# Order of the low-half products and of the joint between mixer and branches in a hybrid decoder step

## What was changed

In a projection the eight products with `wlo` come behind the sixteen with `whi`, and TensorE waits for the high half at the block's start and for the low half only ahead of the eight; the same holds for the branch steps but the first two. In the joint the gates' sigmoids become tanh(x/2), run in the last group ahead of the square for its norm; the factor (1 + tanh)/2 is put into the merges, which add 1, and into the residual sum, which takes 0.5. The six pieces of `br_hi` are made in the order 2, 3, 0, 1, 4, 5, the Ln and Exp of the last norm between them, and of `br_lo` in the order 2, 0, 1, 3, 4, 5, with the last norm between the third and the fourth. The Ln reads its sum from PSUM without a copy.

```diff
@@ -342,6 +342,7 @@
         BACK = [bank[1], bank[5], bank[6], bank[7]]
         BR = UP = [(bP[0], bP[1]), (bY[0], bY[1])]
         BR_LO = [0, 4, 5, 1, 2, 3]
+        HI_ORDER, LO_ORDER = [2, 3, 0, 1, 4, 5], [2, 0, 1, 3, 4, 5]
 
         def rv(o, n, pat=None, **kw):
             w = rt[:, o:o + n]
@@ -862,13 +863,17 @@
                 if not last:
                     evac(g, 10)
                 ch.tell(act_f(gl[:], gl[:], ACT.Gelu_apprx_tanh), gelu_ready, 1)
-                ch(act_f(cv[1][:, 0:1], cv[1][:, 1:2], ACT.Silu))
+                if last:
+                    act_f(ga[:], ga[:], ACT.Tanh, scale=0.5).then_inc(gates_ready, 1)
+                    act_f(gb[:], gb[:], ACT.Tanh, scale=0.5).then_inc(gates_ready, 1)
+                else:
+                    ch(act_f(cv[1][:, 0:1], cv[1][:, 1:2], ACT.Silu))
                 act.wait_ge(y_done.sem, y_done.at(g, 1))
                 ch.tell(act_f(tw[:, :, 0:T], yb[:, ds(2 * g, 2), :], ACT.Square), sq_ready, 1)
                 if not last:
                     evac(g, 11)
-                act.wait_ge(CB_ready.sem, CB_ready.at(g, 2))
-                ch.tell(act_f(rsg, bCB[:, 0:T], ACT.Copy), CB_free, 1)
+                    act.wait_ge(CB_ready.sem, CB_ready.at(g, 2))
+                    ch.tell(act_f(rsg, bCB[:, 0:T], ACT.Copy), CB_free, 1)
 
             evac(0, 0)
             evac(0, 1)
@@ -880,18 +885,23 @@
             ch.peel(G - 1)
             group(G - 1, False, True)
             ch.leave(G)
-            ch(act_f(rsg, rsg, ACT.Ln, bias=EPS, scale=1.0 / 256))
-            root(G)
-
-
-            act_f(ga[:], ga[:], ACT.Sigmoid).then_inc(gates_ready, 1)
-
-            act.wait_ge(lru_tail.sem, lru_tail.at(G - 1, 2))
-            for t in range(6):
+
+            def high_half(t):
                 src = ya[:, 4 * t:4 * t + 4, :] if t < 2 else yb[:, 4 * t - 8:4 * t - 4, :]
                 act_f(br_hi[:, 4 * t:4 * t + 4, :], src, ACT.Copy).then_inc(br_large.sem, 1)
+
             act.sem_inc(b_large.sem, 6 + 2)
-            act_f(gb[:], gb[:], ACT.Sigmoid).then_inc(gates_ready, 1)
+            for t in HI_ORDER[0:2]:
+                high_half(t)
+            act.wait_ge(lru_tail.sem, lru_tail.at(G - 1, 1))
+            for t in HI_ORDER[2:4]:
+                high_half(t)
+            act.wait_ge(CB_ready.sem, CB_ready.at(G - 1, 2))
+            ch(act_f(rsg, bCB[:, 0:T], ACT.Ln, bias=EPS, scale=1.0 / 256))
+            root(G)
+            high_half(HI_ORDER[4])
+            act.wait_ge(lru_tail.sem, lru_tail.at(G - 1, 2))
+            high_half(HI_ORDER[5])
 
             def branch_large(i, s, slot):
                 act.wait_ge(landed[slot], i * 16 + 16 * (2 * G * (slot < 5) + (s + 2) // 6 + 1))
@@ -1255,18 +1265,23 @@
                 group(g, False, False)
             ch.peel(G - 1)
             group(G - 1, False, True)
+            dve.sem_inc(b_small.sem, 6 + 2)
+            dve.sem_inc(br_done.sem, 2)
+
+            def low_half(t):
+                y = (ya[:, 4 * t:4 * t + 4, :] if t < 2 else yb[:, 4 * t - 8:4 * t - 4, :])
+                dve.wait_ge(br_large.sem, br_large.at(0, HI_ORDER.index(t) + 1))
+                if t == 3:
+                    dve.wait_ge(state_out, 16 * 3 * G + 1)
+                v.tensor_tensor(br_lo[:, 4 * BR_LO[t]:4 * BR_LO[t] + 4, :], y, br_hi[:, 4 * t:4 * t + 4, :].bitcast(F32), ALU.subtract).then_inc(br_small.sem, 1)
+
+            for t in LO_ORDER[0:3]:
+                low_half(t)
             norm_rows(G)
             dve.sem_inc(lru_tail.sem, 1)
             ch.leave(G)
-
-            dve.sem_inc(b_small.sem, 6 + 2)
-            dve.sem_inc(br_done.sem, 2)
-            for t in range(6):
-                y = (ya[:, 4 * t:4 * t + 4, :] if t < 2 else yb[:, 4 * t - 8:4 * t - 4, :])
-                dve.wait_ge(br_large.sem, br_large.at(0, t + 1))
-                if t == 3:
-                    dve.wait_ge(state_out, 16 * 3 * G + 1)
-                v.tensor_tensor(br_lo[:, 4 * BR_LO[t]:4 * BR_LO[t] + 4, :], y, br_hi[:, 4 * t:4 * t + 4, :].bitcast(F32), ALU.subtract).then_inc(br_small.sem, 1)
+            for t in LO_ORDER[3:6]:
+                low_half(t)
 
             def branch_step(i, n):
 
@@ -1288,8 +1303,9 @@
             def merge(i, jj):
                 dve.wait_ge(gates_ready, 2)
                 dve.wait_ge(b_done.sem, b_done.at(i, 3 * jj + 3))
-                ch(v.tensor_tensor(u[:], BR[jj][0][:, 0:T], ga[:, ds(2 * i + jj, 1), :].rearrange("p o t -> p (o t)"), ALU.mult))
-                ch(v.tensor_tensor(ii[:], BR[jj][1][:, 0:T], gb[:, ds(2 * i + jj, 1), :].rearrange("p o t -> p (o t)"), ALU.mult))
+                for dst, b, gate in ((u, BR[jj][0], ga), (ii, BR[jj][1], gb)):
+                    ch(v.scalar_tensor_tensor(out=dst[:], in0=gate[:, ds(2 * i + jj, 1), :].rearrange("p o t -> p (o t)"), scalar=1.0,
+                                              in1=b[:, 0:T], op0=ALU.add, op1=ALU.mult))
                 ch.tell(v.tensor_tensor(mg[:, ds(2 * i + jj, 1), :].rearrange("p o t -> p (o t)"), u[:], ii[:], ALU.add), br_done, jj + 1)
 
             with dve.Fori(0, 3) as i:
@@ -1305,7 +1321,8 @@
 
             for j in range(8):
                 dve.wait_ge(used[6 + j % 4], 1 + j // 4)
-                ch.step(v.tensor_tensor(xT[:, j, :], xT[:, j, :], R4[j % 4][:, 0:T], ALU.add), dve_mid, f"x2_{j}")
+                ch.step(v.scalar_tensor_tensor(out=xT[:, j, :], in0=R4[j % 4][:, 0:T], scalar=0.5, in1=xT[:, j, :],
+                                               op0=ALU.mult, op1=ALU.add), dve_mid, f"x2_{j}")
                 ch.step(v.tensor_scalar(xg[:, j, :], xT[:, j, :], par[:, C_GFFN + j:C_GFFN + j + 1], None, ALU.mult), dve_mid, f"xf{j}")
                 if j > 0:
                     sum_x2(j - 1)
@@ -1496,13 +1513,15 @@
 
             def proj(g, i):
 
-                pe.wait_ge(w_small.sem, w_small.at(g, i + 1))
+                pe.wait_ge(w_large.sem, w_large.at(g, i + 1))
                 pe.wait_ge(proj_free.sem, proj_free.at(g, i - 1))
                 for k in range(KC):
-                    hi, lo = (t[i % 2][:, k * P:(k + 1) * P] for t in (whi, wlo))
+                    hi = whi[i % 2][:, k * P:(k + 1) * P]
                     mm(bP[i % 2][:, 0:T], hi, h_hi[:, k, :], start=(k == 0), stop=False)
                     mm(bP[i % 2][:, 0:T], hi, h_lo[:, k, :], start=False, stop=False)
-                    ins = mm(bP[i % 2][:, 0:T], lo, h_hi[:, k, :], start=False, stop=(k == KC - 1))
+                pe.wait_ge(w_small.sem, w_small.at(g, i + 1))
+                for k in range(KC):
+                    ins = mm(bP[i % 2][:, 0:T], wlo[i % 2][:, k * P:(k + 1) * P], h_hi[:, k, :], start=False, stop=(k == KC - 1))
                 ins.then_inc(projected.sem, 1)
 
             pe.wait_ge(dve_pro.sem, dve_pro.at("hl"))
@@ -1653,7 +1672,7 @@
             with pe.Fori(0, G - 1) as g:
                 group(g, False)
             group(G - 1, True)
-            pe.wait_ge(lru_tail.sem, lru_tail.at(G - 1, 2))
+            pe.wait_ge(lru_tail.sem, lru_tail.at(G - 1, 1))
 
             def branch_matmuls(i, first):
 
@@ -1661,18 +1680,26 @@
                     jj, t = s // 3, s % 3
                     if t == 0:
                         pe.wait_ge(br_done.sem, br_done.at(i, jj - 1))
-                    pe.wait_ge(b_small.sem, b_small.at(i, s + 1))
                     out = BR[jj][t > 0][:, 0:T]
+                    low_last = not (first and s < 2)
+                    pe.wait_ge(b_large.sem, b_large.at(i, s + 1))
+                    if not low_last:
+                        pe.wait_ge(b_small.sem, b_small.at(i, s + 1))
                     for k in range(KC):
                         if first and s < 3 and k % 4 == 0:
-                            pe.wait_ge(br_large.sem, br_large.at(0, 2 * t + k // 4 + 1))
-                        for w in (whi, wlo):
-                            mm(out, w[s % 2][:, k * P:(k + 1) * P], br_hi[:, 8 * t + k, :], start=(k == 0 and w is whi and t < 2), stop=False)
+                            pe.wait_ge(br_large.sem, br_large.at(0, HI_ORDER.index(2 * t + k // 4) + 1))
+                        mm(out, whi[s % 2][:, k * P:(k + 1) * P], br_hi[:, 8 * t + k, :], start=(k == 0 and t < 2), stop=False)
+                        if not low_last:
+                            mm(out, wlo[s % 2][:, k * P:(k + 1) * P], br_hi[:, 8 * t + k, :], start=False, stop=False)
                     for k in range(KC):
                         if first and s < 3 and k % 4 == 0:
-                            pe.wait_ge(br_small.sem, br_small.at(0, 2 * t + k // 4 + 1))
+                            pe.wait_ge(br_small.sem, br_small.at(0, LO_ORDER.index(2 * t + k // 4) + 1))
                         ins = mm(out, whi[s % 2][:, k * P:(k + 1) * P], br_lo[:, 4 * BR_LO[2 * t + k // 4] + k % 4, :], start=False,
-                                 stop=(k == KC - 1 and t != 1))
+                                 stop=(k == KC - 1 and t != 1 and not low_last))
+                    if low_last:
```

(3 more changed lines are left out.)

## The program it belongs to

```python
h = rmsnorm(x, lw['g_mix'])
proj = h @ lw['w_in']                       # 1024 x 10272, float32
lru_in, lru_gate, z = proj[..., :o1], proj[..., o1:o2], proj[..., o2:o3]
xbc, dt_raw = proj[..., o3:o4], proj[..., o4:o5]
gate_a, gate_b = proj[..., o5:o6], proj[..., o6:]
...
y_a = hs.astype(x.dtype) * jax.nn.gelu(lru_gate)
...
y_b = y_ssd.reshape(bsz, L, D_INNER) * jax.nn.silu(z.astype(jnp.float32))
y_b = grouped_rmsnorm(y_b, lw['ssd_norm_g'], SSD_GROUPS).astype(x.dtype)
merged = jax.nn.sigmoid(gate_a) * (y_a @ lw['w_br_lru']) + jax.nn.sigmoid(gate_b) * (y_b @ lw['w_br_ssd'])
x = x + merged @ lw['w_out']
x = x + hier_moe(rmsnorm(x, lw['g_ffn']), ...)
```

## Baseline

| | |
|---|---|
| time before, median of 3 | 929.39 us (926.02 to 931.17) |
| profiled execution's own time | 929.79 us |
| its span | 928.0 us |
| mean granted TensorE clock, share of full speed | 0.965 |
| PE (TensorE matmul) busy | 852.6 us, 92% |
| DVE (VectorE) busy | 551.7 us, 59% |
| ACT (ScalarE) busy | 458.9 us, 49% |
| projections, one group | 52.4 us |
| joint, stretch 466 to 488 us | PE busy 12.53 of 22 us, granted clock 0.65 |
| branches, stretch 488 to 558 us | PE busy 68.66 of 70 us, granted clock 1.00 |

### Profiler output for the unedited kernel

The page is one execution under the profiler, slowest core; times in us unless marked ns, Lnnn a source line. Parts: engine busy times, 40 slices in busy tenths (PEclk is TensorE's granted clock), DMA queues, the critical chain, the costliest instruction groups (busy, mean ns, idle before and its releaser), DMA issues.

```text
span 928.0 us, 16530 instructions
## 1 busy us (share of the span) xinstructions
PE 852.6 (92%) x5345; PEld 646.9 (70%) x5345; DVE 551.7 (59%) x1045; ACT 458.9 (49%) x782; POOL 170.9 (18%) x220
## 2 busy tenths in 40 slices
PE   6679999999999898999959999899999999999896
PEld 4478889988989788898849997674434343434474
DVE  2676878787787878788864542374333242423544
ACT  2476786877778786878773321362111111111243
POOL 0034325352423324252300000032000000000000
PEclk9879998999999999999969999989999999999998
DMA  8146382827456282827265504957999999999501
GB/s 218 46 98 167 85 222 71 229 77 212 111 133 173 74 231 68 232 73 217 84 188 171 169 23 121 370 226 261 391 394 394 393 395 393 396 392 396 179 1 51
DMA packets 208602, 188.53 MB, mean 203 GB/s; under 512 B 8000, under 2 KB 166392, under 8 KB 208568
## 3 DMA queue, kind: packets, MB, share of 16 engines
q1 hardware_dynamic: 206116, 186.53, 62.4%
q10 hardware_dynamic: 2452, 1.57, 0.6%
HBM read 176.88 MB, written 11.21 MB: 203 GB/s over the span
## 4 chain that ended last, share of the span: by engine, by line
PE 74%; DVE 12%; ACT 6%; issue 5%; DMA 1%; DVEq 1%; ACTq 0%; SPq 0%
PE bank L1813 12%; PE bank L1503 7%; PE bank L1844 6%; PE bank L1504 6%; PE bank L1505 6%; PE bank L1670 5%; PE bank L1769 4%; PE bank L1576 3%; PE bank L1699 3%; PE bank L1864 3%; PE bank L1674 3%; PE bank L1570 2%; DVE cv L1112 1%; PE bank L1763 1%; DVE arena L1229 1%
## 5 line engine op out<-in xcount | busy, mean ns | idle before, releaser
L1503 PE MATMUL bank<-h_hi,whi 128*128 128x288 f32 x640 | 199.0, 311 | 13.7 <-DVE wlo L1047 13.5
L1504 PE MATMUL bank<-h_lo,whi 128*128 128x288 f32 x640 | 191.7, 299 | 0.0
L1505 PE MATMUL bank<-h_hi,wlo 128*128 128x288 f32 x640 | 191.0, 298 | 0.0
L1503 PEld LDWEIGHTS bank<-h_hi,whi 128*128 128x128 f32 x640 | 123.0, 192 | 23.3 <-DVE wlo L1047 17.3
L1398 DVE TENSOR_TENSOR xT<-xT,bank 128x288 f32<-128x288 f32 x128 | 49.6, 449 | 147.0 <-PE bank L1769 146.8
L1047 DVE TENSOR_TENSOR wlo<-wb,whi 128x1024 fp32r<-128x1024 f32 x82 | 108.4, 1323 | 27.3 <-ACT whi L733 20.1
L1504 PEld LDWEIGHTS bank<-h_lo,whi 128*128 128x128 f32 x640 | 123.4, 193 | 0.8
L1505 PEld LDWEIGHTS bank<-h_hi,wlo 128*128 128x128 f32 x640 | 123.1, 192 | 0.0
L733 ACT ACTIVATE whi<-wb 128x1024 fp32r<-128x1024 f32 x82 | 86.9, 1061 | 27.1 <-PE bank L1505 14.3
L974 ACT ACTIVATE Gs<-bank 128x512 f32<-128x512 f32 x16 | 9.6, 597 | 139.2 <-PE bank L1813 139.2
L1844 PE MATMUL bank<-wb,a_T 128*64 128x512 f32 x256 | 58.5, 598 | 4.7 <-DVE a_T L1407 4.7
(11 more groups left out here) (388 smaller groups left out, 1602.1 us busy)
## 6 DMA issues: line engine op xcount, KB each, us to landing
wb<-in_w SPq DMA_DIRECT2D x80, 1024.0 KB, 12.6
wb<-in_w_in SPq DMA_DIRECT2D x80, 512.0 KB, 3.9
wb3a<-in_w SPq DMA_DIRECT2D x16, 1024.0 KB, 12.5
arena<-in_state_ssd SPq DMA_DIRECT2D x16, 512.0 KB, 5.8
out_new_ssd_s<-arena SPq DMA_DIRECT2D x16, 512.0 KB, 5.9
wb<-in_w_br_ssd SPq DMA_DIRECT2D x16, 512.0 KB, 3.7
wb<-in_w_br_lru SPq DMA_DIRECT2D x8, 512.0 KB, 4.2
wb<-in_w_out SPq DMA_DIRECT2D x8, 512.0 KB, 4.3
```

Source lines behind the costliest of these rows:

```text
L1503: mm(bP[i % 2][:, 0:T], hi, h_hi[:, k, :], start=(k == 0), stop=False)
L1504: mm(bP[i % 2][:, 0:T], hi, h_lo[:, k, :], start=False, stop=False)
L1505: ins = mm(bP[i % 2][:, 0:T], lo, h_hi[:, k, :], start=False, stop=(k == KC - 1))
```

## On the chip

The edit saved 1.1% of the run time.

The changed kernel took 919.69 us (median of 7, 917.68 to 923.19) beside 929.70 us of the kernel before (median of 7). The ratio is 0.9892, 95% interval 0.9872 to 0.9911: 10 us faster. The profiled executions have spans of 916.3 and 928.0 us; that pair differs by 11.7 us.

A forecast was written before the change was run, and what follows sets the result against it. The prediction took the kernel as bound by TensorE, busy 92% of the span, with its idle time to be won. Projections 5 plus joint 6.5 made 11.5 us off 929.4: 918 us, range 912 to 923.

The forecast's parts named there:

- the joint: Between last group and branches: first branch product 5.5 us earlier, third step's 0.8 us wait gone; put at 6.5 us.
- the projections: In the eight groups: low-half waits vanish, TensorE waits at the small products instead; some 0.65 us a group, 5 us.
- the step on the gates: In the joint: the gates' tanhs go ahead of the square and delay it by about 2.2 us, to 467.4.
- the third step's wait: In the branch steps: the 0.8 us wait for the third step's low half goes too.
- the expected 1.2 us: Chain theory for the cut convolutions: undisturbed groups shorten from 51.8 to about 50.6 us, 8 us over the eight.

## Review

### Why the prediction was right: the sum held, one term was too large and one too small

The forecast was 918 us (912 to 923), and 919.69 us was measured. The main cause of the gain is the joint between the last group and the branches. With the joint and the branch steps changed alone and the projections left as they were, the kernel took 921.78 us beside 930.62 (ratio 0.9903, 0.9872 to 0.9933), 9 of the 10 us. That the sum came within 2 us is in part luck: the joint was put 2.5 us too low and the projections 3.3 us too high, by what each gave alone.

- **The joint, forecast 6.5 us.** The mechanism was right: Ln, Exp, the last norm and the gates' sigmoids stood ahead of the first high piece, although four of six pieces don't need that norm. The distance from the last norm's sum to the first branch product fell from 10.94 to 3.48 us (7.5 us), and 0.7 us came in the branch steps. The size was too small, since the step on the gates failed: the forecast had the two tanhs hold up the square ahead of the norm by 2.2 us. That is what comes out if a table load of 1.28 us stands between gelu and tanh. There is no load in the trace, and the square followed the last multiply of `yb` by 0.28 us, where it had been 0.1 us. The 2.0 us between are what the first branch product came earlier than forecast (7.5 us for 5.5). The tanhs fill idle time of ScalarE and cost almost nothing.
- **Its parts.** Moving the gates alone gave 3.5 us (927.23 us, ratio 0.9962); the pieces and the steps give the rest. In the traces, from the last norm's sum to the product with `w_out`, the gates gave 2.4 us, the order of the pieces 2.2 and the order of products in the steps 3.6. With the old order of products in the branch steps the joint's change kept only 3.6 us (926.54 us beside 929.59): the first piece comes early in either case, but the third step then stands idle 2.25 us for its low half and runs mostly at half clock. The early start pays only if the step behind it doesn't wait; the forecast named the third step's wait and priced it at 0.8 us, the wait of before, where it would have grown.
- **The projections, forecast 5 us.** This term was mis-sized. The waits for the low half, 13.5 us, vanished, and 8.6 us came back ahead of the small products behind the fourth convolution, as was forecast; an undisturbed group is 0.55 us shorter (52.37 to 51.8) where 0.65 was said. But the forecast multiplied this by eight groups and left the clock out. The order of products changed alone took 928.21 us beside 930.62 (ratio 0.9982, 0.9960 to 1.0004), 1.7 us. In its trace two of the groups ran at a mean granted clock of 0.94 and lasted 53.3 us, 1.5 us more than the undisturbed ones, and from the first group's small products to the last's it took 365.8 us where the kernel before took 363.7. That trace is of the slowest of ten executions: four with a mean clock of 0.953 to 0.956 took 928.7 to 931.5 us, the other six, at 0.962 to 0.964, took 925.5 to 928.2 us. So the clock takes back a part of the gain that differs from one execution to the next.
- **Why the groups gained so little.** At full clock a group is set by the run of VectorE's convolutions and ScalarE's evacuations, taps and silus, up to the small products. With one multiply-add of each of four convolutions cut short, and nothing changed on TensorE, groups fell from 51.8 to 51.2 us and the kernel to 913.69 us; with 0.46 us more on VectorE they rose to 52.14 us. How the rest is shared between the two engines is open: half of the expected 1.2 us came when the convolutions were cut short, and 1.1 us of the wait stayed.
- **The clock.** Between 100 and 440 us, the time at half clock (granted clock 0.50, 1.2 GHz) was 13.6, 13.6, 13.6 and 20.4 us in the four profiled kernels with the old order of the projections' products, and 23.8, 27.2, 17.0 and 20.4 us in the four with the new one. Half clock costs little where TensorE would have waited: in the whole change, the group from 327.40 to 379.19 us has a mean clock of 0.97 and lasts 51.8 us like one at full clock. A group at full clock has a wait of 0.87 us for the square of its norm, and in this one it is gone. A second stretch in a group finds no such wait: the group from 274.09 to 327.40 us, whose clock fell once more just behind the small products (276 to 280 us), lasted 1.5 us longer, with the 1.56 us wait ahead of the next small products unchanged. The page "TensorE: Matmul & The Clock Gate" of the Trainium skill (Part 1) says that the default is the throttled state and that activity releases it. The stretch from 464 to 468 us of the joint at clock 0.50, where TensorE did only four products and waited, agrees; the higher half-clock time of the better fed projections is not what one would read from that rule alone. Why the clock falls there is open. That the new order has a part in it is likely: the mean clock over whole executions has a median of 0.964 (20) before and 0.962 (10) with the projections changed alone, and of 0.9675 (4) with the joint alone and 0.963 (7) with both. But two of the four traces with the new order lie within the range of the others, so it is not shown.
- **The profiled pair.** It differs by 11.7 us where the medians differ by 10.0. From the product with `w_out` to the experts' gather, code that is the same in both, it took 59.5 us before and 56.5 after; the six other profiled kernels have 56.1 to 58.3 us there. That stretch of before had 6.8 us at half clock. A pair of profiles alone would have credited 2 to 3 us of this to the change.

### What to carry to other kernels

List for each piece of a joint what it needs: work that needs only earlier groups goes ahead of the last norm, and function work on data that has long been there goes into an engine's idle time ahead of the wait it has anyway. When a start is moved forward, look at the second and third step behind it too, since the wait can move there. A wait of the busiest engine that vanishes is worth only what the next wait of the same loop leaves of it: follow the chain of the other engines to the next point where they meet, and count waits there.

### What the runs showed of the hardware

- Gelu (the tanh form) followed by two tanhs took one table load of 1.28 us ahead of the gelu and none between them; the gates' sigmoids had taken one of their own. The page "ScalarE: Activation LUTs" of the Trainium skill (section "Table sets: the hidden batching unit") has the rule to batch functions by set, and this agrees. The same section puts Ln and Exp into one set; here Ln at 470.22 and Exp at 471.95 have a load of 1.28 us each ahead of them, and the measurement decides.
- A load cost its 1.28 us and 0.01 to 0.02 us behind it (459.28 after 457.99 + 1.28); the load at 470.65 began 0.02 us behind the end of the Ln (470.22 + 0.41). The same page, in "What ACT_TABLE_LOAD costs", adds a drain of about 1.38 us to each switch. No such gap is in these rows, ahead of a load or behind it.
- TensorE at half clock (0.50, 1.2 GHz) took 0.24 us from one 128x288 product to the next (468.38 to 468.62 us in the trace after), and 0.13 us at full clock (471.11 to 471.24 us). A wait of 2.25 us ahead of the third branch step was followed by half clock for most of that step.
